# Key-score order, token chunks, routing searches and bank rotation in a one-core decoder layer

### Which function is being tuned?

```python
q = (xc @ w_query).reshape(PEER_CHUNK, PEER_HEADS, 2, HALF_KEY)
s = jnp.einsum('chpe,hpne->chpn', q, sub_keys).astype(jnp.float32)
ts, ti = lax.top_k(s, PEER_TOPK)
cand = ts[:, :, 0, :, None] + ts[:, :, 1, None, :]
cs, ci = lax.top_k(cand.reshape(PEER_CHUNK, PEER_HEADS, PEER_TOPK * PEER_TOPK), PEER_TOPK)
i1 = jnp.take_along_axis(ti[:, :, 0], ci // PEER_TOPK, axis=-1)
i2 = jnp.take_along_axis(ti[:, :, 1], ci % PEER_TOPK, axis=-1)
idx = i1 * N_KEYS + i2
gate = jax.nn.softmax(cs, axis=-1)
a = jnp.einsum('cd,chkd->chk', xc, peer_u[idx])
act = (jax.nn.gelu(a.astype(jnp.float32), approximate=False) * gate).astype(xc.dtype)
return jnp.einsum('chk,chkd->cd', act, peer_v[idx])
```

### Which lines change?

The last two key scores (14 and 15) are issued behind `peer_u` units 0 and 1, where they stood ahead of unit 0. The tokens are held in three chunks of 96 for scores and routing, where they were 128, 128 and 32. The routing searches two lists at a time with each kind of instruction, straight in the score tile and into the final tiles, in unrolled code; before it copied each list to a work tile, searched it, and copied the result out, in a hardware loop. The names and gates are turned ahead of unit 38 instead of unit 39. ScalarE no longer waits for all key scores before the first `peer_u` block. The products of `peer_v` start with the other two banks of the four (3 and 4), and the wait for the last `peer_u` eviction moves to the second unit. Some tiles move in the arena to make room.

```diff
-            act.wait_ge(sc_ev, NHALF + 2)
             with act.Fori(0, BEFORE - 1) as i:
                 peer_block(i)
...
-                ve.tensor_copy(SC[:, 0:2, l, :], ps[:, KEY_BANK[l % 2], 0:256].rearrange("p (c n) -> p c n", c=2))
-                ve.tensor_copy(SC[0:NS, 2, l, :], ps[0:NS, KEY_BANK[l % 2], 256:384]).then_inc(sc_ev, 1)
+                ve.tensor_copy(SC[:, :, l, :], ps[0:TC, KEY_BANK[l % 2], 0:CH * P].rearrange("p (c n) -> p c n", c=CH))\
+                    .then_inc(sc_ev, 1)
...
-            def top16(scores, best, index):
+            def top16(lists):
                 def stage(make):
+                    for n, (scores, best, index) in enumerate(lists):
+                        for c in range(CH):
+                            mark = own.inc(make(scores[:, c], best[:, c], index[:, c]))
+                    return mark
+                hold(stage(lambda x, v, m: ve.max(v[:, 0:8], x)))
+                hold(stage(lambda x, v, m: ve.max_index(m[:, 0:8], v[:, 0:8], x)))
+                hold(stage(lambda x, v, m: ve.match_replace(x, v[:, 0:8], x, -3.0e38)))
+                hold(stage(lambda x, v, m: ve.max(v[:, 8:16], x)))
+                return stage(lambda x, v, m: ve.max_index(m[:, 8:16], v[:, 8:16], x))
+            names = TI.bitcast(U32)
+            for i in range(0, NHALF, 2):
+                found = top16([(SC[:, :, l, :], TV[:, :, l, :], names[:, :, l, :]) for l in (i, i + 1)])
...
-            with ve.Fori(0, NHALF) as i:
-                own.start(i, 1 + 15)
-                hold(own.inc(ve.tensor_copy(LS[:, :, 0:P],
-                                            SC[:, :, bass.ds(i, 1), :].rearrange("p c a n -> p c (a n)"))))
-                top16([LS[:, c, 0:P] for c in range(CH)], [LV[:, c, :] for c in range(CH)],
-                      [LI[:, c, :].bitcast(U32) for c in range(CH)])
-                ve.tensor_copy(TV[:, :, bass.ds(i, 1), :].rearrange("p c a n -> p c (a n)"), LV)
-                ve.tensor_copy(TI[:, :, bass.ds(i, 1), :].rearrange("p c a n -> p c (a n)"),
-                               LI.bitcast(U32)).then_inc(r_idx, 1)
...
-                ve.tensor_tensor(R[:, j, :], R[:, j, :], ps[:, ROT[o % 4], 0:T], ALU.add).then_inc(ev_dve, 1)
+                ve.tensor_tensor(R[:, j, :], R[:, j, :], ps[:, ROT[(o + 2) % 4], 0:T], ALU.add).then_inc(ev_dve, 1)
...
-                    product(ROT[2 * (j % 2) + o], j % 2, [(8 * o + k, k) for k in range(8)], mh, ml, UNIT0[phase] + i + j)
+                    product(ROT[(2 * j + o + first) % 4], j % 2, [(8 * o + k, k) for k in range(8)], mh, ml, UNIT0[phase] + i + j)
...
-                for c, n in ((0, P), (1, P), (2, NS)):
-                    last = pe.matmul(ps[0:n, b:b + 1, c * P:c * P + P], QT[:, j, c * P:c * P + n], rhs,
+                for c in range(CH):
+                    last = pe.matmul(ps[0:TC, b:b + 1, c * P:c * P + P], QT[:, j, c * TC:c * TC + TC], rhs,
                                      start=True, stop=True)
...
-            key_scores(14, 0)
-            key_scores(15, 1)
             pe.wait_ge(n_hi, KT)
             pe.wait_ge(n_lo, KT // 2)
...
-            with pe.Fori(0, BEFORE - 1) as i:
+            for j in range(8):
+                u_unit(0, j)
+                if j < 2:
+                    key_scores(NHALF - 2 + j, j)
+            with pe.Fori(1, BEFORE - 1) as i:
                 for j in range(8):
                     u_unit(8 * i, j)
             for j in range(8):
-                if j == 7:
-                    pe.wait_ge(r_idx, NHALF + PH + 1)
+                if j == 6:
+                    pe.wait_ge(r_idx, 1)
...
-            pe.wait_ge(ev_act, ACT_EV0["peer_u"] + 128)
             pe.wait_ge(act_ready, 8)
             def v_unit(i, s, j):
+                if j == 1:
+                    pe.wait_ge(ev_act, ACT_EV0["peer_u"] + 128)
                 pairs("peer_v", 16 * i + 8 * s, j,
-                      lambda k: bh[:, 8 * s + k, 0:T], lambda k: bl[:, 8 * s + k, 0:T])
+                      lambda k: bh[:, 8 * s + k, 0:T], lambda k: bl[:, 8 * s + k, 0:T], first=2)
```

More of the change, by code:

```diff
@@ L47 @@
 CH = 3
+TC = T // CH
 NHALF = 2 * PH
@@ L238, in layer @@
         SQ = GG[:, 26:28, :]
-        SUMF, SQF, FIRST, VAR, RS0, MEAN = (GG[:, n, :] for n in (22, 23, 24, 25, 28, 31))
+        SUMF, SQF, FIRST, VAR, RS0 = (GG[:, n, :] for n in (22, 23, 24, 25, 28))
         ST, o_st = carve(0, 2, 4, T)
-        SK, o = carve(0, NHALF, P)
-        QT, o = carve(o, 2, T)
+        QT, o = carve(o_st, 2, T)
+        LS, _ = carve(o, 2, CH, TOPK * TOPK)
         SC, o = carve(o, CH, NHALF, P)
+        SK, _ = carve(o, NHALF, P)
         TV, o = carve(o, CH, NHALF, TOPK)
@@ L249, in layer @@
         CI, o = carve(o, CH, PH, TOPK)
-        LS, o = carve(o, CH, TOPK * TOPK)
-        LV, o = carve(o, CH, TOPK)
-        LI, o = carve(o, CH, TOPK)
         X1, o = carve(o, CH, PH, TOPK)
@@ L258, in layer @@
         CS1, o = carve(o, CH, PH, 1)
+        SC, TV, TI, CV, CI, LS, X1, X2, GA, I1, I2, CS1 = (
+            t[0:TC] for t in (SC, TV, TI, CV, CI, LS, X1, X2, GA, I1, I2, CS1))
+        MEAN, o = carve(o, T)
         AB, o_ab = carve(o_st, 2, 8, T)
@@ L1043, in _ @@
             norm_stats(ve, link, 0)
-            ve.sem_inc(sc_ev, 1)
-            ve.memset(SC[:, 2], 0.0).then_inc(sc_ev, 1)
-            ve.wait_ge(sc_ev, 2)
+            ve.sem_inc(sc_ev, 2)
             def key_scores_copy(l):
                 ve.wait_ge(r_pe, l + 1)
-                ve.tensor_copy(SC[:, 0:2, l, :], ps[:, KEY_BANK[l % 2], 0:256].rearrange("p (c n) -> p c n", c=2))
-                ve.tensor_copy(SC[0:NS, 2, l, :], ps[0:NS, KEY_BANK[l % 2], 256:384]).then_inc(sc_ev, 1)
+                ve.tensor_copy(SC[:, :, l, :], ps[0:TC, KEY_BANK[l % 2], 0:CH * P].rearrange("p (c n) -> p c n", c=CH))\
+                    .then_inc(sc_ev, 1)
             def ev_query(l):
@@ L1098, in hold @@
                 ve.tensor_copy(tiny[:, 1:2], tiny[:, 0:1])
-            def top16(scores, best, index):
+            def top16(lists):
                 def stage(make):
-                    for c in range(CH):
[L1104 to L1111, removed]
@@ L1114, in _ @@
-            with ve.Fori(0, NHALF) as i:
-                own.start(i, 1 + 15)
-                hold(own.inc(ve.tensor_copy(LS[:, :, 0:P],
-                                            SC[:, :, bass.ds(i, 1), :].rearrange("p c a n -> p c (a n)"))))
-                top16([LS[:, c, 0:P] for c in range(CH)], [LV[:, c, :] for c in range(CH)],
-                      [LI[:, c, :].bitcast(U32) for c in range(CH)])
-                ve.tensor_copy(TV[:, :, bass.ds(i, 1), :].rearrange("p c a n -> p c (a n)"), LV)
-                ve.tensor_copy(TI[:, :, bass.ds(i, 1), :].rearrange("p c a n -> p c (a n)"),
-                               LI.bitcast(U32)).then_inc(r_idx, 1)
-                ve.wait_ge(r_idx, i + 1)
-                own.stop(NHALF)
@@ L1127, in _ @@
[L1127 to L1133, removed]
-                hold(mark)
[L1135 to L1141, removed]
+                    for n, (scores, best, index) in enumerate(lists):
+                        for c in range(CH):
+                            mark = own.inc(make(scores[:, c], best[:, c], index[:, c]))
@@ new lines, in _ @@
+            ve.wait_ge(dve, found)
+            link(ve.tensor_copy(TI, names))
+            chosen = CI.bitcast(U32)
+            for h in range(0, PH, 2):
+                for n in range(2):
+                    a, b = (TV[:, :, 2 * (h + n) + half, :] for half in range(2))
+                    for c in range(CH):
+                        mark = own.inc(ve.tensor_tensor(LS[:, n, c, :].rearrange("p (a b) -> p a b", a=16),
+                                                        bc(a[:, c], 2, 16), bc(b[:, c], 1, 16), ALU.add))
+                hold(mark)
+                found = top16([(LS[:, n], CV[:, :, h + n, :], chosen[:, :, h + n, :]) for n in range(2)])
+                ve.wait_ge(dve, found)
@@ L1144, in _ @@
             link(ve.tensor_copy(CS1, CV[:, :, :, 0:1]))
             flat = lambda t: t.rearrange("p c h k -> p (c h) k")
-            ve.tensor_tensor(flat(CV), flat(CV), flat(CS1).broadcast_to([P, CH * PH, TOPK]), ALU.subtract)\
+            ve.tensor_tensor(flat(CV), flat(CV), flat(CS1).broadcast_to([TC, CH * PH, TOPK]), ALU.subtract)\
                 .then_inc(r_exp_in, 1)
@@ L1153, in _ @@
             link(ve.tensor_copy(X2, I2.bitcast(U32)))
-            iota16 = OB[:, 0:TOPK]
-            link(ve.tensor_copy(iota16, C("iota")[:, 0:TOPK]))
-            picked = SB4.rearrange("p b n -> p (b n)").rearrange("p (m j) -> p m j", j=TOPK)
+            iota16 = OB[0:TC, 0:TOPK]
+            link(ve.tensor_copy(iota16, C("iota")[0:TC, 0:TOPK]))
+            picked = SB4[0:TC].rearrange("p b n -> p (b n)").rearrange("p (m j) -> p m j", j=TOPK)
             for c in range(CH):
@@ L1167, in _ @@
             link(ve.reciprocal(CS1, CS1))
```

(20 more changed lines are left out.)

### What does the profiler show before the change?

One profiled execution on the slowest core, in us unless ns is written; L12 is line 12 of the kernel. 1 busy time (PEld: TensorE's weight loads), 2 busy tenths in 40 slices (PEclk: granted clock), 3 DMA queues, 4 the chain that ended last, 5 costly groups with the idle time before them and its releaser, 6 DMA issues.

```text
span 2368.3 us, 48104 instructions
## 1 busy us (share of the span) xinstructions
PE 2331.2 (98%) x17515; PEld 2315.8 (98%) x17515; DVE 1436.5 (61%) x2485; ACT 880.4 (37%) x1079; POOL 1723.4 (73%) x711
## 2 busy tenths in 40 slices
PE   8999999999999999999999999999999999999996
PEld 8999999999999999999999999999999999999996
DVE  2874464365378997556556550547666677666656
ACT  4434453345543443333333333333333333333333
POOL 6875667776667777767676677777777777777775
PEclk9999999999999999999999999999999999999998
DMA  6553436654445555666666667866666666666552
GB/s 232 167 200 125 151 130 207 206 178 154 141 141 181 187 181 180 201 212 214 215 214 208 211 203 240 278 221 201 206 205 218 218 217 206 201 207 216 192 169 102
DMA packets 137074, 458.09 MB, mean 193 GB/s; under 512 B 13840, under 2 KB 32528, under 8 KB 136464
## 3 DMA queue, kind: packets, MB, share of 16 engines
q1 hardware_dynamic: 112752, 416.36, 54.2%
q10 hardware_dynamic: 24264, 40.93, 4.6%
HBM read 416.35 MB, written 43.28 MB: 194 GB/s over the span
## 4 chain that ended last, share of the span: by engine, by line
PE 84%; issue 7%; POOL 6%; DVE 2%; DMA 0%; ACT 0%; POOLq 0%; SPq 0%; DVEq 0%; ACTq 0%
PE ps L1291 28%; PE ps L1297 27%; PE ps L1292 27%; POOL w_lo L598 6%; PE ps L1575 1%; PE ps L1523 0%; DMA R<-in_xT 0%; PE ps L1504 0%; DVE a_lo L869 0%; DVE R L478 0%; ACT w_hi L625 0%; DVE gate_lo L1175 0%; DVE b_lo L402 0%; DVE gate_hi L1174 0%; DVE ps L454 0%
## 5 line engine op out<-in xcount | busy, mean ns | idle before, releaser
L598 POOL TENSOR_TENSOR w_lo<-raw,w_hi 128x1024 fp32r<-128x1024 f32 x700 | 1713.6, 2470 | 626.1 <-ACT w_hi L625 618.3
L625 ACT ACTIVATE w_hi<-raw 128x1024 fp32r<-128x1024 f32 x696 | 698.3, 1052 | 706.2 <-PE ps L1297 672.8
L1291 PE MATMUL ps<-a_hi,w_hi 128*128 128x288 f32 x3104 | 840.7, 299 | 2.3 <-DVE a_lo L1076 1.7
L1292 PE MATMUL ps<-a_lo,w_hi 128*128 128x288 f32 x3104 | 838.5, 296 | 0.0
L1291 PE MATMUL ps<-b_hi,w_hi 128*128 128x288 f32 (+1 forms) x2432 | 654.5, 296 | 1.3 <-ACT F L794 0.9
L1292 PE MATMUL ps<-b_lo,w_hi 128*128 128x288 f32 (+1 forms) x2432 | 651.8, 294 | 0.0
L1291 PEld LDWEIGHTS ps<-a_hi,w_hi 128*128 128x128 f32 x3104 | 587.3, 189 | 5.0 <-issue 4.0
L1292 PEld LDWEIGHTS ps<-a_lo,w_hi 128*128 128x128 f32 x3104 | 586.0, 189 | 0.1
L1291 PEld LDWEIGHTS ps<-b_hi,w_hi 128*128 128x128 f32 x2432 | 456.6, 188 | 4.6 <-issue 4.5
L1292 PEld LDWEIGHTS ps<-b_lo,w_hi 128*128 128x128 f32 x2432 | 458.1, 188 | 0.1
L1297 PE MATMUL ps<-a_hi,w_lo 128*128 128x288 f32 x3104 | 443.8, 295 | 0.0
(11 more groups left out here) (201 smaller groups left out, 1248.9 us busy)
## 6 DMA issues: line engine op xcount, KB each, us to landing
raw<-in_peer_u SPq DMA_DIRECT2D x256, 512.0 KB, 4.1
raw<-in_peer_v SPq DMA_DIRECT2D x256, 512.0 KB, 4.0
raw<-in_w_in SPq DMA_DIRECT2D x104, 512.0 KB, 3.9
gelu_scratch<-F ACTq DMA_DIRECT2D x32, 576.0 KB, 5.6
gate_scratch<-g_stage ACTq DMA_DIRECT2D x36, 512.0 KB, 5.9
F<-gelu_scratch SPq DMA_DIRECT2D x32, 576.0 KB, 5.7
raw<-in_w_out SPq DMA_DIRECT2D x32, 512.0 KB, 3.7
raw<-in_w_query SPq DMA_DIRECT2D x32, 512.0 KB, 3.6
```

What stands on the lines that cost most here:

```text
L598: pool.tensor_tensor(wl[:, j, s], raw[:, j, s], wh[:, j, s].bitcast(F32), ALU.subtract).then_inc(lo_ready, 1)
L625: act.activation(wh[:, k, s], raw[:, k, s], ACT.Copy).then_inc(hi_ready, 1)
L1291: pe.matmul(out, w, mh(k), start=(n == 0), stop=False)
L1292: pe.matmul(out, w, ml(k), start=False, stop=False)
```

### How long did it take before?

| what | value |
|---|---|
| median of 3 runs | 2368.59 us (2368.13 to 2370.88) |
| the profiled execution's own time | 2370.13 us |
| its span | 2368.3 us |
| TensorE matmul busy | 2331.2 us, 98% |
| VectorE busy | 1436.5 us, 61% |
| ScalarE busy | 880.4 us, 37% |
| GpSimd busy | 1723.4 us, 73% |
| mean granted TensorE clock | 0.993 of full |
| chain that ended last | TensorE 84%, issue 7%, GpSimd 6%, VectorE 2% |

### What did the forecast say?

TensorE, with matmuls in flight for 98% of the span, was taken as the bound; 1.8 - 0.2 - 0.3 - 1.8 - 0.9 = -1.4 us gave 2367.2 us, between 2364.0 and 2370.2 us, within 0.2% at 0.86.

### What happened to the run time?

The edit hardly moved the run time (-0.36%).

| what | before | after |
|---|---|---|
| median of 6 runs each | 2369.85 us (2368.13 to 2370.88) | 2360.43 us (2359.51 to 2362.08) |
| ratio | | 0.9964, 95% interval 0.9954 to 0.9973 |
| the profiled execution's own time | 2370.13 us | 2360.93 us |
| its span | 2368.3 us | 2359.1 us |
| TensorE matmul busy | 2331.2 us | 2323.9 us |

By the medians the kernel became 9.4 us faster, 0.40%; the ratio, taken over the runs, puts it at 0.36%. The prediction said 2367.2 us, no difference that can be told, and at best 2363 us.

A forecast was written before the change was run, and what follows sets the result against it.

The forecast's parts named there:

- chunks of 96 leave the matmul count as it was: In scores and routing on TensorE: unrolled code and chunks of 96 change no matmul count, with no term in the sum.
- The moved key scores do not release the first expert unit: End of query stage: TensorE idles about 5 us instead of 3.1, then key scores 14 and 15 add 1.8 us.
- The earlier release of `h`: Before the first expert unit: the single score copy on VectorE brings the last low part forward, -0.2 us.
- The slow clock: First 6 us after TensorE's restart at 1.2 GHz: expected to stay, perhaps with a slightly earlier return, -0.3 us.
- the best case of the prediction: Unit 0 at full speed gives 3 us more; with earlier `h`, 2363 us; chance of over 0.2% faster 0.09.
- The one-hots wait of 1.84 us: Turning the routing result one unit earlier hides this TensorE wait, if the routing is ready: -1.8 us.
- the eviction wait of 0.88 us: Start of the last product: starting in the other banks hides this wait, -0.9 us.
- The routing on VectorE: Starts about 16 us later, was 12.9 us early, sheds some 45 us, so the earlier turning's gain holds.
- the case that the prediction named for a slower kernel: Longer slow stretch behind the longer idle time, or stalls in unrolled code: near 2371 us, chance of slower 0.05.

### Why was the prediction wrong?

The main cause of the measured 9.4 us is that the narrow third chunk is gone. A third chunk of 32 token columns next to full tiles cost TensorE 0.31 us for each key score, 4.1 us in the query stage, and in the turning of names and gates the three chunks of 96 saved 0.9 us more (0.6 us came back by widening the third chunk alone). These 5.0 us were not in the prediction. Widening only the third chunk to 128 columns in the kernel before brought the distance from one key score to the next from 7.44 to 7.13 us (the change itself: 7.12 us), and the first expert unit 4.2 us forward. Together with the earlier turning and the other banks this reached 2360.37 us, against 2360.43 us for the whole change.

- **The step that failed** was the sentence that chunks of 96 leave the matmul count as it was, and so cost and bring nothing. The count is the same, 96 records in both, but the cost was not in the count. A 32-wide tile made its key score 0.11 us longer and the first full matmul behind it 0.20 us (0.33 us between starts instead of 0.13). A 64-wide tile in the same place cost the same (7.47 us from one to the next). Thirteen such distances in the query stage are 4.1 us. The turning, whose third chunk was 32 rows, went from 1.64 to 0.91 us, and turning and unit together took 0.9 us less from one eviction to the next (7.16 instead of 8.07 us). The Trainium skill, TensorEngine Tiling (Array Packing), Key Properties, states that "Changing tiling mode (not just tile) drains the TensorE". The same page of the Trainium skill, Available Configurations, lists 128x64 and 128x32 beside the full 128x128. The trace agrees as far as it goes: 32 and 64 paid 0.3 us, 96 and 128 nothing. That it is a drain is the page's word; the traces show only where the time is lost.
- **The moved key scores do not release the first expert unit**, said the prediction; its idle time grows from 3.1 to about 5 us and the two scores then stand in line. That held: the idle stretch was 4.76 us. Their price was forecast at 1.8 us, 0.9 us each, which fits a key score with the narrow chunk (0.87 us to the product behind it, in the kernel before). It was 1.3 us: with the two scores put back ahead of the first unit, units 1 and 2 followed their predecessors 0.66 and 0.65 us sooner. That kernel took 2358.47 us, 1.0 us less than the kernel after when each is held against the kernel before as launched beside it, so in the traces this part of the change costs 1.3 us, and no gain from it shows.
- **The earlier release of `h`**, forecast at 0.2 us from the single score copy: counted from key score 13, the last low part was ready 0.18 us earlier. TensorE then started 0.10 us behind it instead of 0.44, which the prediction did not have. Every traced kernel that has the first block in unrolled code shows the 0.10, and every one with the loop the 0.44; no run puts the loop alone back, so it is not shown as the cause. Together this is the 0.5 us by which the lead grew there.
- **The slow clock**, expected to stay near 6 us behind the restart and to return 0.3 us of work, returned 1.1 us of it in the two traces: 3.4 us at 1.2 GHz instead of 6. This was luck and not the change, as far as the runs show. With only the turning and the banks of the change, a kernel whose code up to there is that of the kernel before, the slow stretch behind the restart was also 3.4 us; with the third chunk 64 wide it was 5.5 us. Where the clock did not fall, the first unit was done 8.0 us after its start instead of 10.7, so the best case of the prediction, 3 us for unit 0 at full speed, was near the size. Some of this luck may be in the medians: the kernel before took 2369.85 us there, and 2368.91 and 2369.13 us in two later series.
- **The one-hots wait of 1.84 us and the eviction wait of 0.88 us** went as forecast. These two parts alone gave 2.5 us (interval 0.7 to 5.2 us, from the ratio 0.9978 to 0.9997).
- **The routing on VectorE** was forecast to start 16 us later, to become some 45 us shorter, and to have no effect but slack. Its first search started 10.3 us later (685.55 against 675.29 us), it took some 43 us less, and then it waited 34.1 us for the turning, where it waited 12.9 us before:

```profile
913.02 0.95 DVE L1161 COPY F<-ps 128x288 f32<-128x288 f32 x2 [34.14 <-PE ps L1551]
```

TensorE needed none of this: with the old searches and the earlier turning it waited for nothing more, and the kernel with the wide chunk, the turning and the banks but without the new routing was level with the whole change.

The reasoning was careful about waits and blind to the stream between them. The profile called TensorE 98% busy, and the prediction took busy time as fixed. It was busy time that shrank, by 7.3 us (2331.2 to 2323.9 us).

The range missed for the same reason. It ran from 2364.0 to 2370.2 us, and the unforeseen terms of 4.1 us in the query stage and 0.9 us in the turning alone carry 2367.2 us below its lower end. The case that the prediction named for a slower kernel, near 2371 us, is 0.1% above the kernel before and would itself have counted as no change.

About 0.5 us of lead came before the first key score, where the kernels are alike. The trace of before shows a 0.8 us wait for a low activation half and a 0.4 us wait for a low weight half there that the trace of after lacks. This is left as scatter between executions.

### What carries over to other kernels?

When an engine is 98% busy, compare the distance between repeated groups of instructions, not only the waits: an odd remainder tile can cost more in the full tiles around it than in itself. Cut 288 into three times 96 rather than 128, 128 and 32, or let the last chunk overlap its neighbour at full width. A short wait that is harmless now can be followed by a slow clock when something ahead of it is made quicker, as when the shorter turning let the wait for one-hots grow from 1.84 to 2.48 us, so remove it along with the other.

Before a difference of 1 or 2 us is put down to an edit, look at the granted clock in places that the edit does not touch.

### What did the runs show of the hardware that was not expected?

- After waits of 2.48 and 2.8 us in otherwise full work the granted clock fell to 1.2 GHz; after a wait of 1.84 us it did not. The fall took about 1.7 us of work in the first case, so that wait cost over one and a half times what it shows. The length of a wait is not all that counts: near 196 us the clock fell in every trace, behind one wait of 0.45 us at 185 us.
- The length of a slow stretch changes between executions of the same code. At the restart it was 6.8 us (some of it before the first unit) in the kernel before and in the one with the 64-wide chunk, 3.4 us in five other kernels, the kernel after among them, and nothing in the one with the key scores put back. Near 196 us, where no edit changes the work, it was 6.8 us in four traces, 3.4 us in three and 10.2 us in one. The first key score starts accordingly, at 568.4 to 569.0 us, at 566.9 to 567.0 us and at 570.2 us. What decides the length is not settled by these runs.
- The times of whole launches scatter with it. Of 13 launches of the kernel before in one series, the seven with a mean granted clock of 0.994 took 2367.68 to 2368.91 us, and the six with 0.993 took 2369.27 to 2370.81 us.
